# In the token-mixing stage of a hybrid encoder block, TensorE runs transposes and values ahead of the scores in each slot

## The chip, the cores and the metric

The kernel runs on one core of a Trainium2 chip. The metric is device time in microseconds (us) for one launch. TensorE (PE in the profile) multiplies matrices and makes transposes, VectorE (DVE), ScalarE (ACT) and GpSimd (POOL) do elementwise work, SyncE (SP) issues most transfers. Each engine takes its own instructions in order, and they meet through semaphores.

## The reference, cut to what matters

One residual block over 2048 tokens of width 1024. The change lies in the two token mixers, which the kernel runs side by side:

```python
def stick_breaking_attention(q, k, v):        # 8 heads of 64, blocks of 128 queries
    z = einsum(q, k) * dh ** -0.5
    mask = key_pos < q_pos
    log_keep = where(mask, log_sigmoid(-z), 0)
    later = cumsum(log_keep, reverse=True) - log_keep
    a = where(mask, exp(log_sigmoid(z) + later), 0)
    return einsum(a, v)

def gated_delta_rule(q, k, v, g, beta):       # 4 heads of 128, chunks along the tokens
    a = where(strict, beta * (k k^T) * gamma, 0)
    u, w = triangular_solve(I + a, [v * beta, k * beta * exp(g)])
    for each chunk:                           # scan over the state
        v_new = u - w @ state
        o = q_dec @ state + qk @ v_new
        state = state * exp(g_last) + k_dec^T @ v_new
```

Around them: an input projection, output projections with gates, cross attention to a memory, a mixture of experts, and norms. None of these is touched.

## The kernel before

The program is a row of phases. `phase_project` makes the projections, `phase_mix` runs both mixers, then come `phase_merge`, `phase_route`, `phase_experts` and `phase_combine`. Only `phase_mix` (from line 603) is touched, and in it only the order of calls in TensorE's loop body.

`phase_mix` turns a hardware loop over the 8 attention heads. The first seven turns are one loop, the last is written out after it. A turn has NS = 40 slots, numbered n = 0 to 39 here. The same slot also carries a step of the delta rule: each turn does two of its 16 chunks, chunk c = 0 in slots 0 to 19 and c = 1 in slots 20 to 39 (SPREAD = 20). So a slot has an attention part, pipelined over ten slots, and a delta part.

The attention pipeline works on steps (one tile of 128 queries against up to 512 keys). In its slot n TensorE makes the scores of step n+9 into one of two PSUM banks (`C_bank_z`). ScalarE in slot n makes two sigmoids of step n+8 out of such a bank, `C_keep` and then `C_sig`. VectorE scans step n+7 (`C_prod`). GpSimd multiplies the two into the weights of step n+6 (`C_att`). TensorE transposes unit n+2 of the weights into one of two banks (`C_bank_t`). ScalarE copies unit n+1 rounded (`C_a_hi`) and VectorE makes what is left over, its low part (`C_a_lo`). TensorE multiplies unit n with the values (`C_bank_o`).

What holds these parts of TensorE's slot n:

- `scores(n+9)` needs its bank free: both sigmoids of step n+7, made by ScalarE in its slot n-1.
- `transposes(n+2)` needs its bank free: the low part of unit n, made by VectorE in its slot n-1; every fourth one also waits for GpSimd's weights.
- `values(n)` needs that same low part of unit n.
- `delta(n)` needs results of ScalarE and VectorE for the delta rule. In each chunk, slot position 0 makes three products of keys and gates, position 3 four transposes of A (line 822), even positions 4 to 14 a product Y (line 817, `C_d_X,C_d_AT`), odd positions 5 to 15 the products that update X and XT (line 817, `C_d_Y,C_d_XT`), 16 and 17 the new values, the state and the output, 19 a sum of squares (line 894).

ScalarE's slot is `high`, `weights`, then its delta part. VectorE's slot is `scan`, `low_part`, then its delta part. Their order is as written, by hand; no scheduler moves anything. On TensorE the order was scores, transposes, values, delta, save that in slots 0, 16, 28 and 36 (I_FIRST, the first of a block of queries) the values come behind the delta part.

Of the kernel before, what the change touches and what calls it, by code (L numbers as in the profile page):

```python
# [602 lines left out]
def phase_mix(nc, t):  # L603

    with Phase(nc, "C") as ph:
# [5 lines left out]
        NS = len(groups) * TB  # L611
        SCORES, WEIGHTS, SCAN, WEIGH, TURN, SPLIT = 9, 8, 7, 6, 2, 1

        def step(s):
            i, j = groups[(s % NS) // TB]
            return i, j, s % TB, (s % TB + 1) * P if i == j else BLK

        def unit(u):
            i, j = groups[(u % NS) // TB]
            return i, j, u % TB, u % TB * P if i == j else 0  # L620
# [78 lines left out]
        with nc.Block() as block:  # L699
# [58 lines left out]
            def _(pe):  # L758

                def scores(head, s):  # L760
                    i, j, m, w = step(s)
                    if m == 0:
                        pe.wait_ge(k_split, head * NQB + (NQB * (s // NS) + NQB - j))
                        pe.wait_ge(q_split, head * NQB + (NQB * (s // NS) + NQB - i))
                    if s >= NZB:
                        pe.wait_ge(sig_done, head * NS + (s + 1 - NZB))
                        pe.wait_ge(keep_done, head * NS + (s + 1 - NZB))
                    tile_q = q2[:, i * BLK + m * P:i * BLK + (m + 1) * P]
                    keys = slice(j * BLK, j * BLK + w)
                    z = bz[s % NZB]  # L770
                    nc.tensor.matmul(z[:, 0:w], tile_q, k2_hi[:, keys], start=True, stop=False)  # L771
                    last = nc.tensor.matmul(z[:, 0:w], tile_q, k2_lo[:, keys], start=False, stop=i != j)
                    if i == j:
                        last = nc.tensor.matmul(z[:, w - P:w], ident, neg, start=False, stop=True)
                    last.then_inc(z_done, 1)

                def transposes(head, u):
                    i, j, k, q0 = unit(u)
                    if k == 0:
                        pe.wait_ge(att_done, head * NS + (u + TB))  # L780
                    if u >= NTB:
                        pe.wait_ge(a_split, head * NS + (u + 1 - NTB))
                    for m in range(q0 // P, TB):
                        first = BLK - step(u - k + m)[3]
                        last = nc.tensor.transpose(bt[u % NTB][:, m * P:(m + 1) * P],  # L785
                                                   att[(u - k + m) % NATT][:, first + k * P:first + (k + 1) * P], ident)
                    last.then_inc(trans_done, 1)

                def values(head, u):
                    i, j, k, q0 = unit(u)  # L790
                    if u in (0, 8):
                        pe.wait_ge(v_copied, head * NV + (1 if u == 0 else 2))
                    pe.wait_ge(a_split, head * NS + (u + 1))
                    if u in I_FIRST:
                        pe.wait_ge(o_copied, head * NQB + I_FIRST[u])
                    v_tile = j * TB + k
                    whole = u in I_LAST and q0 == 0
                    nc.tensor.matmul(bo[:, q0:BLK], v2[:, v_tile, :], a_hi[u % NTB][:, q0:BLK], start=u in I_FIRST, stop=False)
                    last = nc.tensor.matmul(bo[:, q0:BLK], v2[:, v_tile, :], a_lo[u % NTB][:, q0:BLK], start=False, stop=whole)
                    if u in I_LAST and not whole:  # L800
                        last = nc.tensor.matmul(bo[:, :], nil[:, :], a_hi[u % NTB][:, :], start=False, stop=True)
                    last.then_inc(av_done, 1)
# [24 lines left out]
                def body(head, more):  # L827
# [66 lines left out]
                            nc.tensor.matmul(b3[:, :], ones, o_sq[:, :], start=True, stop=True).then_inc(s["oss_mm"], 1)  # L894

                    for n in range(NS):
                        if more or n + SCORES < NS:
                            scores(head, n + SCORES)
                        if more or n + TURN < NS:
                            transposes(head, n + TURN)  # L900
                        if n not in I_FIRST:
                            values(head, n)
                        delta(n % SPREAD, n // SPREAD)
                        if n in I_FIRST:
                            values(head, n)
# [9 lines left out]
                with pe.Fori(0, SB_HEADS - 1) as head:  # L915
                    body(head, True)
                body(SB_HEADS - 1, False)

            @block.scalar
# [1434 lines left out]
```

## Time and profile before

| | |
|---|---|
| three runs | 3839.48, 3842.02, 3842.48 us; median 3842.02 |
| profiled execution | 3841.6 us, its span 3839.9 us |
| busy over the span | PE 3372.4 us (88%), PE weight loads 2489.1 (65%), DVE 2035.1 (53%), ACT 1755.2 (46%), POOL 846.4 (22%) |
| mean granted TensorE clock | 0.941 of full |
| mixing stage | from about 1110 us to 2150 us of the span |
| one turn (a head) in it | about 132 us: slot 0 begins at 1385.56 us, and again at 1517.22 us |

The span is what the trace covers; the execution's own time is 1.7 us above it. In the timeline a row is an instruction, or neighbours of one kind merged, with its start, its length, engine, line and operation, output and inputs, and how often. In brackets stands the idle time of that engine just before, and who ended it. A matmul's length in the trace overlaps with its neighbour's, so the distance between starts tells what a piece of work takes. A clock of 1.00 in the windows is 2.4 GHz, 0.50 is 1.2 GHz.

### The profile page before, as it was taken

How to read it: one execution, taken by the hardware profiler on the slowest of the kernel's cores; microseconds unless marked ns; L12 is line 12 of the kernel's file. 1: busy time of each engine (PE TensorE's matmuls, PEld its weight loads, DVE VectorE, ACT ScalarE, POOL GpSimd, SP SyncE). 2: the span in 40 equal slices, each digit the busy share in tenths (PEclk: the TensorE clock that was granted, in tenths of full speed). 3: DMA queues.
4: the chain of work that ended last, by engine and by line, in shares of the span. 5: the costliest groups of instructions: out<-in, count | busy, mean ns of one | idle time of the engine just before them, and what ended most of it. 6: DMA issues, size and time to landing. Idle time of an engine off the chain costs nothing. (4 is left out here: it accounts for less than half of the span.)

```text
span 3839.9 us, 49351 instructions
## 1 busy us (share of the span) xinstructions
PE 3372.4 (88%) x15712; PEld 2489.1 (65%) x15712; DVE 2035.1 (53%) x2846; ACT 1755.2 (46%) x3309; POOL 846.4 (22%) x779
## 2 busy tenths in 40 slices
PE   6999999999969888988888699988669999999990
PEld 5777888888857677777777544433346666666660
DVE  5454000000048888888888424344476666666656
ACT  4453100101046767676777402112236666665657
POOL 5111111111124334344434121111001111111110
PEclk9999999999979999999999899999869999999995
DMA  5112221222131122112111341131147676797958
GB/s 186 65 66 74 75 76 66 80 68 76 66 88 28 48 58 48 31 47 54 28 46 30 113 153 66 44 109 44 67 146 282 247 253 238 253 347 254 344 190 355
DMA packets 243116, 471.13 MB, mean 123 GB/s; under 512 B 25728, under 2 KB 104576, under 8 KB 234624
## 3 DMA queue, kind: packets, MB, share of 16 engines
q1 hardware_dynamic: 224224, 400.27, 31.1%
q0 software_dynamic: 18720, 68.54, 4.8%
q8 instruction: 111, 1.82, 0.2%
q14 instruction: 61, 0.50, 0.0%
HBM read 365.89 MB, written 102.89 MB: 122 GB/s over the span
## 5 line engine op out<-in xcount | busy, mean ns | idle before, releaser
L1075 POOL TENSOR_TENSOR C_att<-C_sig,C_prod 128x512 f32<-128x512 f32 (+2 forms) x320 | 337.5, 1061 | 515.8 <-DVE C_prod L1138 406.2
L351 PE MATMUL B_bank_acc<-h_h_hi,B_w_hi 128*128 128x512 f32 x1376 | 371.4, 392 | 0.0
L351 PE MATMUL B_bank_acc<-h_h_hi,B_w_lo 128*128 128x512 f32 x1376 | 368.1, 390 | 0.0
L351 PE MATMUL B_bank_acc<-h_h_lo,B_w_hi 128*128 128x512 f32 x1376 | 368.0, 390 | 0.0
L2053 DVE SCALAR_TENSOR_TENSOR G_gl<-w_wg,G_gf,G_gh 128x512 fp32r<-128x512 f32 x360 | 243.2, 747 | 234.3 <-PE G_bank_g L2134 145.2
L1244 DVE TENSOR_SCALAR C_nil<-all_const 128x128 fp32r<-128x128 f32 x1 | 0.7, 708 | 691.1 <-PEq L78 691.1
L508 ACT ACTIVATE B_cols_area<-B_bank_acc 128x512 f32<-128x512 f32 x128 | 66.1, 605 | 616.4 <-PE B_bank_acc L351 616.4
L2001 ACT ACTIVATE G_gh<-w_wg,G_gf 128x512 fp32r<-128x512 f32 x360 | 226.9, 711 | 201.3 <-PE G_bank_g L2130 104.2
L2161 PE MATMUL G_bank_y<-w_wd,G_aT 128*128 128x512 f32 x704 | 309.5, 593 | 0.0
L351 PEld LDWEIGHTS B_bank_acc<-h_h_hi,B_w_hi 128*128 128x128 f32 x1376 | 258.4, 188 | 56.9 <-issue 3.8
L351 PEld LDWEIGHTS B_bank_acc<-h_h_lo,B_w_hi 128*128 128x128 f32 x1376 | 258.4, 188 | 53.7
L351 PEld LDWEIGHTS B_bank_acc<-h_h_hi,B_w_lo 128*128 128x128 f32 x1376 | 258.4, 188 | 53.6
L1138 DVE TENSOR_TENSOR_SCAN C_prod<-C_keep,C_prod 128x513 f32<-128x513 f32 x192 | 287.4, 1498 | 3.2 <-ACT C_keep L930 2.9
L771 PE MATMUL C_bank_z<-C_k_hi,C_q 128*128 128x512 f32 (+2 forms) x320 | 156.7, 490 | 101.7 <-ACT C_sig L934 89.1
L2053 DVE SCALAR_TENSOR_TENSOR G_ul<-w_wu,G_gf,G_uh 128x512 fp32r<-128x512 f32 x360 | 242.9, 746 | 0.0
L1405 PE MATMUL E_bank_b<-E_oT_in,E_w_out 128*128 128x512 f32 x512 | 233.7, 608 | 0.7 <-issue 0.7
L2161 PEld LDWEIGHTS G_bank_y<-w_wd,G_aT 128*128 128x128 f32 x704 | 130.6, 191 | 147.3 <-issue 147.3
L2001 ACT ACTIVATE G_uh<-w_wu,G_gf 128x512 fp32r<-128x512 f32 x360 | 225.2, 716 | 0.0
L238 POOL CAST B_w_hi<-B_w 128x1024 fp32r<-128x1024 f32 x44 | 49.0, 1113 | 787.1 <-PE B_bank_acc L351 658.8
L785 PE MATMUL C_bank_t<-all_const,C_att 128*128 128x128 f32 x1088 | 191.4, 295 | 28.5 <-DVE C_a_lo L1144 12.4
L1144 DVE TENSOR_TENSOR C_a_lo<-C_bank_t,C_a_hi 128x512 fp32r<-128x512 f32 (+1 forms) x320 | 188.0, 587 | 51.9 <-ACT C_a_hi L942 51.9
L785 PEld LDWEIGHTS C_bank_t<-all_const,C_att 128*128 128x128 f32 x1088 | 140.9, 151 | 82.3 <-DVE C_a_lo L1144 33.7
(333 smaller groups left out, 6626.9 us busy)
## 6 DMA issues: line engine op xcount, KB each, us to landing
w_wg<-in_we_gate_dram SPq DMA_DIRECT2D x64, 1024.0 KB, 6.5
w_wu<-in_we_up_dram SPq DMA_DIRECT2D x64, 1024.0 KB, 7.3
w_wd<-in_we_down_dram SPq DMA_DIRECT2D x32, 2048.0 KB, 10.7
proj_d<-B_cols_area SPq DMA_DIRECT2D x44, 1024.0 KB, 4.4
B_w<-in_w_in_dram SPq DMA_DIRECT2D x44, 512.0 KB, 4.5
E_gates<-proj_d SPq DMA_DIRECT2D x16, 1024.0 KB, 8.0
H_y<-y_d SPq DMA_DIRECT2D x16, 1024.0 KB, 20.6
C_d_qkvT<-proj_d SPq DMA_DIRECT2D x16, 768.0 KB, 5.1
```

Source lines behind the costliest of these rows:

```text
L238: nc.gpsimd.tensor_copy(w_hi[s][:, :, :], w[:, :, :]).then_inc(w_hi_done, 1)
L351: last = nc.tensor.matmul(acc[s][j][:, :], x[s][:, k, :], y[:, k, j * BLK:(j + 1) * BLK], start=(k == 0 and n == 0), stop=(k == KD - 1 and ...
L508: nc.scalar.activation(stage[s][:, j * BLK:(j + 1) * BLK], acc[s][j][:, :], ACT.Copy if kind == SBG else kind).then_inc(staged[s], 1)
L771: nc.tensor.matmul(z[:, 0:w], tile_q, k2_hi[:, keys], start=True, stop=False)
L785: last = nc.tensor.transpose(bt[u % NTB][:, m * P:(m + 1) * P], att[(u - k + m) % NATT][:, first + k * P:first + (k + 1) * P], ident)
L1075: nc.gpsimd.tensor_tensor(att[s % NATT][:, first:BLK], sig[s % NSIG][:, first:BLK], prod[s % NPROD][:, first + 1:BLK + 1], ALU.mult).then_ ...
L1138: nc.vector.tensor_tensor_scan(prod[s % NPROD][:, first:BLK + 1][:, ::-1], keys, keys, carry, ALU.mult, ALU.bypass).then_inc(scan_done, 1)
L1144: nc.vector.tensor_tensor(a_lo[u % NTB][:, q0:BLK], bt[u % NTB][:, q0:BLK], a_hi[u % NTB][:, q0:BLK].bitcast(F32), ALU.subtract).then_inc( ...
L1405: last = nc.tensor.matmul(b[br][:, :], w_out[:, br * HM + k, m * P:(m + 1) * P], oT_in[:, br * HM + k, :], start=(k == 0), stop=(k == HM - 1))
L2001: nc.scalar.activation(hi[:, k, :], w[:, k, :], ACT.Copy, scale=gf[:, k:k + 1]).then_inc(s["gh_ok" if hi is gh else "uh_ok"], 1)
L2053: nc.vector.scalar_tensor_tensor(lo[:, k, :], w[:, k, :], gf[:, k:k + 1], hi[:, k, :].bitcast(F32), ALU.mult, ALU.subtract).then_inc(lo_ok ...
L2161: last = nc.tensor.matmul(by[c][:, :], aT[:, k, :], wd[q][:, k, c * BLK:(c + 1) * BLK], start=(k == 0), stop=(k == KE - 1))
```

## The change

In TensorE's loop body the call that makes the scores moves from ahead of the transposes and values to behind them, and stays ahead of the delta part. Nothing is added or taken away, on TensorE there are as many instructions as before, and the other engines' programs are the same.

```diff
                     for n in range(NS):
-                        if more or n + SCORES < NS:
-                            scores(head, n + SCORES)
                         if more or n + TURN < NS:
                             transposes(head, n + TURN)
                         if n not in I_FIRST:
                             values(head, n)
+                        if more or n + SCORES < NS:
+                            scores(head, n + SCORES)
                         delta(n % SPREAD, n // SPREAD)
                         if n in I_FIRST:
                             values(head, n)
```

TensorE's rows at slots 23 and 24 (lines 785, 798 and 799 are transposes and values, 771 and 772 scores, 822 the transposes of A); - is before, + is the change:

```order
 L798 MATMUL C_bank_o<-C_a_hi1,C_v2 128x512
 L799 MATMUL C_bank_o<-C_a_lo1,C_v2 128x512
+L766 REGISTER_ALU
+L771 MATMUL C_bank_z0<-C_k2_hi,C_q2 128x512
+L772 MATMUL C_bank_z0<-C_k2_lo,C_q2 128x512
 L842 REGISTER_ALU
 L822 MATMUL C_bank_b1<-all_const,C_d_A 128x128 x4
-L766 REGISTER_ALU
-L771 MATMUL C_bank_z1<-C_k2_hi,C_q2 128x512
-L772 MATMUL C_bank_z1<-C_k2_lo,C_q2 128x512
```

The scores of slot 23 (bank 0) now stand between its values and the transposes of A, and those of slot 24 (bank 1) no longer open slot 24.

TensorE's rows at slot 17, where the scores used to stand ahead of the transpose (the last row is the product for the new state):

```order
+L785 MATMUL C_bank_t1<-all_const,C_att3 128x128
+L798 MATMUL C_bank_o<-C_a_hi1,C_v2 128x384
+L799 MATMUL C_bank_o<-C_a_lo1,C_v2 128x384
 L766 REGISTER_ALU
 L771 MATMUL C_bank_z0<-C_k2_hi,C_q2 128x512
 L772 MATMUL C_bank_z0<-C_k2_lo,C_q2 128x512
-L785 MATMUL C_bank_t1<-all_const,C_att3 128x128
-L798 MATMUL C_bank_o<-C_a_hi1,C_v2 128x384
-L799 MATMUL C_bank_o<-C_a_lo1,C_v2 128x384
 L817 MATMUL C_bank_b2<-C_d_vnew,C_d_kd 128x128 x4
```

The transpose and the values now open the slot, and the scores stand next to the state product.

## Rows read from the trace of the kernel before

**Rows 1.** Windows: length, busy us (instructions) by engine, clock, DMA share, GB/s.
```profile
1382.00:1512.00 130.00, 113.16 (x772) 98.02 (x770) 109.50 (x143) 90.99 (x188) 52.05 (x49) 0.93 0.19 46
```

**Rows 2.** Waits of 1120 to 2150 us: us in total, times, longest.
```profile
PEld C_bank_z L771 <- ACT C_sig L934: 99.7, 57, 3.5
PE C_bank_z L771 <- ACT C_sig L934: 88.5, 46, 3.2
...
PEld C_bank_t L785 <- DVE C_a_lo L1144: 32.7, 66, 1.5
...
PE C_bank_t L785 <- POOL C_att L1075: 12.2, 9, 1.8
```

**Rows 3.** Timeline of PE, slots 19 to 24 of one turn.
```profile
1449.43 0.33 PE L771 MATMUL C_bank_z<-C_k_hi,C_q 128*128 128x128 f32 x1 [1.35 <-ACT C_sig L934]
...
1450.59 1.07 PE L894 MATMUL C_bank_b<-C_d_o_sq,all_const 128*128 128x512 f32 x2
...
1459.00 0.63 PE L785 MATMUL C_bank_t<-all_const,C_att 128*128 128x128 f32 x4 [1.14 <-DVE C_a_lo L1144]
...
1463.06 0.80 PE L771 MATMUL C_bank_z<-C_k_hi,C_q 128*128 128x512 f32 x1 [2.98 <-ACT C_sig L934]
...
1464.08 1.06 PE L785 MATMUL C_bank_t<-all_const,C_att 128*128 128x128 f32 x4
...
1465.79 1.06 PE L822 MATMUL C_bank_b<-all_const,C_d_A 128*128 128x128 f32 x4
...
1469.20 1.09 PE L817 MATMUL C_bank_b<-C_d_X,C_d_AT 128*128 128x128 f32 x8
```

**Rows 4.** Timeline of ACT: the sigmoid that slot 23's scores wait for.
```profile
1462.52 0.48 ACT L934 ACTIVATE C_sig<-C_bank_z 128x384 f32<-128x384 f32 x1
```

**Rows 5.** Timeline of DVE: low parts of units 19, 22, 23 and 24.
```profile
1448.44 0.29 DVE L1144 TENSOR_TENSOR C_a_lo<-C_bank_t,C_a_hi 128x128 fp32r<-128x128 f32 x1 [0.69 <-ACT C_a_hi L942]
...
1458.19 0.67 DVE L1144 TENSOR_TENSOR C_a_lo<-C_bank_t,C_a_hi 128x512 fp32r<-128x512 f32 x1
...
1460.86 0.69 DVE L1144 TENSOR_TENSOR C_a_lo<-C_bank_t,C_a_hi 128x512 fp32r<-128x512 f32 x1 [0.74 <-ACT C_a_hi L942]
...
1464.64 0.66 DVE L1144 TENSOR_TENSOR C_a_lo<-C_bank_t,C_a_hi 128x512 fp32r<-128x512 f32 x1
```

**Rows 6.** Timeline of PE, slots 1, 3 and 4 of that turn.
```profile
1392.26 0.50 PE L771 MATMUL C_bank_z<-C_k_hi,C_q 128*128 128x512 f32 x1 [2.63 <-ACT C_sig L934]
...
1400.05 0.80 PE L771 MATMUL C_bank_z<-C_k_hi,C_q 128*128 128x512 f32 x1 [2.92 <-ACT C_sig L934]
...
1402.24 1.08 PE L822 MATMUL C_bank_b<-all_const,C_d_A 128*128 128x128 f32 x4
...
1405.10 1.05 PE L817 MATMUL C_bank_b<-C_d_X,C_d_AT 128*128 128x128 f32 x8
```

**Rows 7.** Timeline of DVE: low part of unit 4.
```profile
1401.86 0.66 DVE L1144 TENSOR_TENSOR C_a_lo<-C_bank_t,C_a_hi 128x512 fp32r<-128x512 f32 x1
```

**Rows 8.** Timeline of PE: slot 17, then slot 33 of the turn.
```profile
1442.84 0.39 PE L771 MATMUL C_bank_z<-C_k_hi,C_q 128*128 128x512 f32 x1
...
1443.58 0.33 PE L785 MATMUL C_bank_t<-all_const,C_att 128*128 128x128 f32 x1
...
1444.11 1.05 PE L817 MATMUL C_bank_b<-C_d_vnew,C_d_kd 128*128 128x128 f32 x8
...
1496.13 0.42 PE L771 MATMUL C_bank_z<-C_k_hi,C_q 128*128 128x384 f32 x1
...
1497.92 1.05 PE L817 MATMUL C_bank_b<-C_d_Y,C_d_XT 128*128 128x128 f32 x8
```

**Rows 9.** Timeline of DVE: low parts of units 17 and 33.
```profile
1443.01 0.52 DVE L1144 TENSOR_TENSOR C_a_lo<-C_bank_t,C_a_hi 128x384 fp32r<-128x384 f32 x1
...
1496.24 0.67 DVE L1144 TENSOR_TENSOR C_a_lo<-C_bank_t,C_a_hi 128x512 fp32r<-128x512 f32 x1
```

**Rows 10.** Windows of 1 us, PE alone: length, PE busy, clock, DMA share, GB/s.
```profile
1462.00:1463.00 1.00, 0.00 (x0) 0.73 0.00 0
...
1469.00:1470.00 1.00, 1.00 (x8) 0.86 0.00 0
```

## The prediction

> **What bounds the kernel now.** Only the mixing stage can change, some 1040 us of eight turns. I read its windows first: in 130 us of a turn TensorE is busy 113 us, VectorE 110 us and ScalarE 91 us [rows 1]. No engine is full, so the length of a turn is set by chains that pass from one to another, with TensorE carrying most. The waits come next: TensorE waits 88.5 us for the second sigmoid, always at the scores that open a slot, in 46 pieces, nearly six a turn [rows 2]. Behind those blocked scores stand transposes and values that may be ready. But the same view has a second line that counts against the change: 66 times, eight a turn, the weight load of a transpose waited for VectorE's low part, half a microsecond each [rows 2]. There the scores ahead of it were the cover. Last I read the timeline of one turn, slot by slot; the others repeat it within a few tenths. One turn's sum, times eight, is the forecast.
>
> **What is moved.** Two or three matmuls per slot, 40 slots, 8 turns: no instruction is added, no queue but TensorE's own is touched, and SP and POOL have nothing moved past. At full clock the scores take about 0.55 us from start to start. In slot 23 at half clock they take 1464.08 - 1463.06 = 1.02 us, and transposes with values 1465.79 - 1464.08 = 1.71 us [rows 3]. At full clock I halve these, to 0.5 to 0.55 and 0.9 to 0.95. ScalarE gets its scores later in the slot by that 0.95 us. It reads them one slot on, behind `high`, so I cost that at nothing; if that cover fails it shows as a wait of ScalarE for TensorE at the sigmoids.
>
> **Gains, slots 19 and 39.** In slot 19 TensorE stands 1.35 us before the scores start at 1449.43, and the sum of squares follows at 1450.59, 1.16 us on [rows 3]. The low part of unit 19 ends at 1448.73 [rows 5]. So transposes and values (0.6 us, they are narrow here) fit in the wait, the scores start where they did, and the sum of squares comes 0.6 us sooner. ScalarE waits for it to go on. Two such slots a turn: 1.2 us.
>
> **Gain, slots 22 to 24.** Slot 22's transposes wait for a low part that ends at 1458.86 [rows 3, 5], and its scores then end by 1460.6, against a need at ScalarE only behind 1463. In slot 23 the low part of unit 23 is there at 1461.55 [rows 5], the sigmoid ends at 1463.00 [rows 4]. Before, scores, transposes and values all followed 1463.06. Now transposes and values take 1461.6 to 1463.3 at half clock, scores end at 1464.3, the transposes of A at 1465.0. Slot 24 must wait for the low part of unit 24, which ends at 1465.30 [rows 5], then needs 1.71 + 1.02 = 2.7 us to the product Y: 1468.0 against 1469.20 [rows 3]. That is 1.2 us. The wait of 2.98 us gives less than half of itself back, since VectorE is next in line.
>
> **Gain, slots 1 to 4.** Waits of 2.63 and 2.92 us stand in slots 1 and 3 [rows 6]. Slot 1 returns nothing: slot 2's transposes and slot 3's scores wait for the same chain of ScalarE (a table load and sigmoids) as before. Slot 3 brings the transposes of A, at 1402.24 before, forward by over a microsecond. But slot 4 then waits for the low part of unit 4, ready at 1402.52 [rows 7]. With 1.5 us of work at full clock or 2.7 us at half, Y comes at 1404.1 to 1405.2, against 1405.10 [rows 6]: gain 1.0 to -0.1. The clock rises in the middle of this slot today, so I take 0.5.
>
> **Losses.** In an odd slot VectorE first copies XT, scans, then makes the low part, and its work lands after TensorE has come to the next slot. In slot 17 the slot starts at 1442.84, the low part ends at 1443.53, the transpose starts at 1443.58 and the state product at 1444.11 [rows 8, 9]. The scores used to fill 0.55 us of that gap; now it is empty and they come behind: the product is 0.55 us late. In slot 33 the slot starts at 1496.13, the low part ends at 1496.91, and the update product starts at 1497.92 [rows 8, 9]; it goes to 1498.8, and 0.85 us is lost (these scores are masked and have a third product). Read the same way, slot 7 loses 0.4, slots 15 and 16 together 0.3, 27 loses 0.15 and 37 0.55. Slots 5 and 13 are late too, but a wait for XT or for the low part stood behind them already. Sum 0.4 + 0.3 + 0.55 + 0.15 + 0.85 + 0.55 = 2.8 us a turn. Slot 26, where transposes wait for GpSimd (12.2 us in nine waits, [rows 2]), I set at nothing: its chain begins with the gain of slot 24. It costs 0.55 us if not.
>
> **Sum.** Gains 1.2 + 1.2 + 0.5 = 2.9, losses 2.8: at today's clock a turn is 0.1 us shorter. The clock is the open term. It falls to 1.2 GHz at about 1462.3, in the wait before slot 23's scores, and is back at about 1469.1 [rows 10]. With the change TensorE works from 1461.6, and scores lie in what was a wait; if it stays at 2.4 GHz, Y comes at 1465.3 + 1.5 = 1466.8, 1.2 us sooner still, of which later waits on VectorE's chain leave some 0.8 us. I take that for half of the turns: 0.1 + 0.4 = 0.5 us a turn, 4 us in all. From the profiled execution's 3841.6 us that gives 3837.6; the median of the runs is 0.4 us higher, so I say 3838.
>
> By the Trainium skill ("TensorE: Matmul & The Clock Gate", Part 1: The HAM clock gate), the array is throttled by default and activity releases it, so work spread into a gap defends the clock; by that rule alone the half above would be all. That a low clock follows waits, the trace shows [rows 3, 10]; that work of this size in them prevents it, no row here shows.
>
> **Rivals.**
> (a) The clock holds, in slots 21 to 24 in every turn and earlier to return in slots 2 to 4. Then gains are 2.9 + 0.8 + 0.5 = 4.2 against 2.8: 1.4 us a turn, 11 us, 3831. For it: the longest wait shrinks from 2.98 us to about 1 us. Against: in slot 2 a wait of nearly 3 us opens between slot 1's scores and the low part of unit 2, and there the drop stays likely.
> (b) Slower: the low part becomes the tie of every odd slot. The 66 waits of the weight load [rows 2] are eight a turn; if each loses its cover at 0.55 us and none is absorbed, losses are 4.4, and with masked scores 5. Against gains of 2.9 that is 2.1 us a turn longer, 17 us, 3859. It decides from losses above 3.9 us a turn (1 us a turn is 8 us). For it: VectorE is 84% busy and scans are longer beside GpSimd's work. Against: several late slots already have a wait behind them.
> (c) Nothing: the chain of ScalarE at the head of each chunk sets the turn, and what TensorE saves or loses is taken up there: 3841 to 3842.
>
> **How the numbers follow.** A measurement of this kernel tells about 0.2% (7.7 us) from no change. The forecast has 0.40 (own range 3834 to 3842), (a) 0.30, (b) 0.15, (c) 0.15. Faster by over 0.2% (below 3834.3): most of (a) and a little of the forecast, 0.33. Slower (above 3849.7): 0.14 from (b). Within: 0.53. The range takes in (a) and the near half of (b): 3826 to 3850.
>
> **What would show it.** Scores should wait for the second sigmoid under 40 us in all, where 88.5 us stood. Waits of transposes for the low part should grow, from half a microsecond at the weight load to 0.6 us and more at the matmul, in slots 5, 7, 13, 15, 17, 33 and 37. The line of the sum of squares should start 0.5 us sooner after the state product. The clock around slot 23 decides between the forecast and (a). Waits for the low part above 60 us in all would speak for (b). It is wrong altogether if ScalarE starts to wait for scores, which I cost at nothing.

## The result, and the profile after

The change takes 3847.1 us, the kernel before on the same chips 3840.5 us (medians of 20 runs each). The ratio is 1.0019, with a 95% interval of 1.0013 to 1.0026: 0.19% slower, some 7 us. The sign of the forecast was wrong; the time lies in its range. The profiled execution took 3848.98 us, against 3841.6 before.

The page's head and first part, of the change:

```profile
span 3847.3 us, 49351 instructions
...
PE 3373.5 (88%) x15712; PEld 2494.1 (65%) x15712; DVE 2027.2 (53%) x2846; ACT 1754.3 (46%) x3309; POOL 846.7 (22%) x779
```

Nothing there tells a difference, and the windows of 130 us of the same kind as [rows 1] say little more. TensorE is busy 110.20 us where it was 113.16, VectorE and GpSimd have some 2 us less, ScalarE 1 us more. The turn is longer, so the same 130 us hold less of it.

```profile
1382.00:1512.00 130.00, 110.20 (x751) 95.05 (x750) 107.70 (x141) 92.12 (x191) 50.10 (x50) 0.95 0.19 46
```

The mean clock is 0.95 where it was 0.93, and the turn is still longer. The waits of 1120 to 2160 us (us in total, times, longest), of the change:

```profile
PEld C_bank_t L785 <- DVE C_a_lo L1144: 129.9, 115, 3.2
PE C_bank_t L785 <- DVE C_a_lo L1144: 107.2, 120, 3.7
...
PE C_bank_t L785 <- POOL C_att L1075: 13.3, 8, 1.9
...
PE C_bank_z L771 <- ACT C_sig L934: 6.0, 15, 0.8
```

The 88.5 us in which scores waited for the second sigmoid [rows 2] are down to 6.0, as the change means them to be. In their place transposes wait 107.2 us for VectorE's low part, 120 times, fifteen a turn. In the same stretch of the kernel before this line reads:

```profile
PE C_bank_t L785 <- DVE C_a_lo L1144: 12.4, 12, 1.6
```

TensorE comes to an operation that opens the slot and isn't ready, as before; only the operation is another.

**Where the time lies.** I measured one turn in each trace between marks that both kernels have, products of the delta rule, and compared the distances between their starts. The turn is the one from 1382.69 us before and from 1385.54 us in the change, the third of the eight. It is not typical everywhere, so the fifth column gives the difference of the means of turns 2 to 7, which have all their marks in the loop.

| from mark to mark | before, us | change, us | difference | mean of turns 2 to 7 | predicted |
|---|---|---|---|---|---|
| sum of squares (slot 39) to transposes of A (slot 3) | 19.55 | 17.84 | -1.71 | -1.29 | |
| to Y (slot 4) | 2.86 | 4.63 | +1.77 | +1.42 | -0.5 with the one above |
| to sum of squares (slot 19) | 45.49 | 46.25 | +0.76 | +0.83 | +0.65 |
| to Y (slot 24) | 18.61 | 16.20 | -2.41 | -1.95 | -1.2, or -2.4 if the clock holds |
| to Y (slot 26) | 7.55 | 9.16 | +1.61 | +1.19 | 0 |
| to sum of squares (slot 39) | 38.09 | 38.97 | +0.88 | +0.91 | +0.95 |
| the turn | 132.15 | 133.05 | +0.90 | +1.12 | -0.5 |

Turns 2 to 8 are 7.5 us longer together, and the profiled spans differ by 7.4. In the compared turn the last stretch, the third and the fourth came out within 0.15 us of a figure in the working. The fourth depends on the turn: before, it took 18.1 to 18.6 us in the four turns in which the clock was low there for some 7 us, and 17.4 to 17.8 us in the four in which it was low for half of that. In the change it takes 16.2 us (16.0 in the last turn). Two places did not come out: slot 26, 1.6 us off, and slots 1 to 4 (the first two stretches together), 0.6 us off. They show in TensorE's timeline of the change (start, length, instruction; in brackets the idle time before it and who ended it), at slot 3's transposes of A, slot 4, slot 17 (transpose and state product), slots 22 to 24, and slot 26:

```profile
1403.38 0.60 PE L822 MATMUL C_bank_b<-all_const,C_d_A 128*128 128x128 f32 x4
...
1405.41 1.09 PE L785 MATMUL C_bank_t<-all_const,C_att 128*128 128x128 f32 x4 [1.44 <-DVE C_a_lo L1144]
...
1408.01 1.48 PE L817 MATMUL C_bank_b<-C_d_X,C_d_AT 128*128 128x128 f32 x8
...
1447.40 0.33 PE L785 MATMUL C_bank_t<-all_const,C_att 128*128 128x128 f32 x1 [0.58 <-DVE C_a_lo L1144]
...
1448.38 1.05 PE L817 MATMUL C_bank_b<-C_d_vnew,C_d_kd 128*128 128x128 f32 x8
...
1462.67 0.63 PE L785 MATMUL C_bank_t<-all_const,C_att 128*128 128x128 f32 x4 [1.82 <-DVE C_a_lo L1144]
...
1465.27 0.66 PE L785 MATMUL C_bank_t<-all_const,C_att 128*128 128x128 f32 x4 [0.82 <-DVE C_a_lo L1144]
...
1469.04 0.66 PE L785 MATMUL C_bank_t<-all_const,C_att 128*128 128x128 f32 x4 [1.14 <-DVE C_a_lo L1144]
...
1470.46 1.05 PE L817 MATMUL C_bank_b<-C_d_X,C_d_AT 128*128 128x128 f32 x8
...
1477.05 1.06 PE L785 MATMUL C_bank_t<-all_const,C_att 128*128 128x128 f32 x4 [1.62 <-POOL C_att L1075]
...
1478.77 0.63 PE L771 MATMUL C_bank_z<-C_k_hi,C_q 128*128 128x512 f32 x1
...
1479.62 1.51 PE L817 MATMUL C_bank_b<-C_d_X,C_d_AT 128*128 128x128 f32 x8
```

In slot 17 the state product starts 0.98 us after the transpose, where it was 0.53 [rows 8]: the scores now stand between. In slots 22 to 24 the wait of 2.98 us is gone, three shorter ones stand there, and transposes take 0.63 to 0.66 us, at full clock, where slot 23's took 1.06 [rows 3]. In slot 26 transposes take 1.06 us, where in the kernel before they took 0.66. The same slot in the timeline of the kernel before:

```profile
1474.02 0.50 PE L771 MATMUL C_bank_z<-C_k_hi,C_q 128*128 128x512 f32 x1
...
1475.79 0.66 PE L785 MATMUL C_bank_t<-all_const,C_att 128*128 128x128 f32 x4 [1.03 <-POOL C_att L1075]
...
1476.75 1.05 PE L817 MATMUL C_bank_b<-C_d_X,C_d_AT 128*128 128x128 f32 x8
```

From Y of slot 24 to the transposes of slot 26 it is 1475.79 - 1469.20 = 6.59 us before, and 1477.05 - 1470.46 = 6.59 us in the change. That these two agree to the hundredth is chance, for before it is 6.6 to 7.3 us in turns 2 to 7, as Y of slot 24 comes sooner or later with the clock. From the transposes of A in slot 23, GpSimd's weights let slot 26 start after 10.0 us in each of these turns before, and after 9.7 to 9.8 us in the change. So all of the loss comes behind them. From transposes to Y it was 0.95 to 0.96 us in every turn, and is 2.57 in this one and 2.53 on the mean of turns 2 to 7. The scores used to fill the front of the time in which GpSimd made the weights; now all of it is empty, 1.62 us, the clock falls at its end, and the scores come behind it. Windows of 1 us, TensorE alone (length, busy, clock, DMA share, GB/s), of the change:

```profile
1463.00:1464.00 1.00, 1.00 (x7) 1.00 0.00 0
...
1467.00:1468.00 1.00, 0.90 (x6) 1.00 0.00 0
...
1477.00:1478.00 1.00, 0.95 (x5) 0.58 0.28 86
1478.00:1479.00 1.00, 1.00 (x4) 0.50 0.07 16
```

The clock is whole through slot 23, where it was low [rows 10], and falls at slot 26. It does so in seven of the eight turns, for some 3.4 us each; the fall of slot 23 is gone in all eight. Over the stage (windows of 1 us from 1120 to 2170 us, each counted as twice what its clock lacks to 1.00) the time at 1.2 GHz is 133 us before and 119 us in the change.

### The profile page after: what moved, and what is told of

It is laid out like the page before. It is cut to its first block and busy times, and to the rows that moved or that the text cites. A ratio compares the mean times of both kernels' runs of the same rounds, so it can differ in the third digit from the quotient of the medians.

```text
span 3847.3 us, 49351 instructions
## 1 busy us (share of the span) xinstructions
PE 3373.5 (88%) x15712; PEld 2494.1 (65%) x15712; DVE 2027.2 (53%) x2846; ACT 1754.3 (46%) x3309; POOL 846.7 (22%) x779
## 3 DMA queue, kind: packets, MB, share of 16 engines
q8 instruction: 111, 1.82, 0.2%
## 5 line engine op out<-in xcount | busy, mean ns | idle before, releaser
L785 PE MATMUL C_bank_t<-all_const,C_att 128*128 128x128 f32 x1088 | 192.3, 295 | 134.8 <-DVE C_a_lo L1144 107.8
L785 PEld LDWEIGHTS C_bank_t<-all_const,C_att 128*128 128x128 f32 x1088 | 128.3, 147 | 191.0 <-DVE C_a_lo L1144 131.0
L942 ACT ACTIVATE C_a_hi<-C_bank_t 128x512 fp32r<-128x512 f32 (+1 forms) x320 | 172.2, 538 | 23.3 <-PE C_bank_o L799 12.5
```

Of the source, the lines that this page charges most:

```text
L942: nc.scalar.activation(a_hi[u % NTB][:, q0:BLK], bt[u % NTB][:, q0:BLK], ACT.Copy).then_inc(a_high, 1)
```

## The experiments

All times are medians, each ratio is to the kernel before on the same chip with its 95% interval. In the other kernels' traces a line number is one or a few higher than in the two above, since lines are added above; `transposes` is L785 here and L786 or L787 there, and L794 in the kernel with the filler. They ran in three groups of four, each group on one chip with the kernel before beside it.

**Kernel slot26_old.** The change, with the old order in slot 26 alone:

```diff
+        BEHIND = set(range(NS)) - {26}
...
                     for n in range(NS):
+                        if n not in BEHIND and (more or n + SCORES < NS):
+                            scores(head, n + SCORES)
...
-                        if more or n + SCORES < NS:
+                        if n in BEHIND and (more or n + SCORES < NS):
                             scores(head, n + SCORES)
```

> The changed kernel (3847.1 us, ratio 1.0019 to the kernel before), but with the scores ahead of the transposes again in slot 26 alone. Theory A (lost cover: the scores used to run while TensorE waited for GpSimd's weights there, and without them the idle stretch of 1.6 us brings the low clock into this slot): Y of slot 26 comes 0.55 us sooner a turn if the clock still falls there, 1.6 us if it does not, so 3834 to 3843 us, ratio 0.998 to 1.001. Theory B (the pipeline as a whole suffers because ScalarE gets its scores later in every slot): one slot of 40 changes nothing, 3847 us, ratio 1.002.

Measured: 3836.8 us, ratio 0.9995 [0.9986, 1.0004]. Its interval lies below that of the change (1.0013 to 1.0026). The timeline of TensorE in slot 26 of this kernel:

```profile
1470.32 0.50 PE L772 MATMUL C_bank_z<-C_k_hi,C_q 128*128 128x512 f32 x1
...
1472.01 0.66 PE L786 MATMUL C_bank_t<-all_const,C_att 128*128 128x128 f32 x4 [0.95 <-POOL C_att L1078]
...
1472.97 1.05 PE L818 MATMUL C_bank_b<-C_d_X,C_d_AT 128*128 128x128 f32 x8
```

From Y of slot 24 it is again 7.55 us to Y of slot 26, and transposes take 0.66 us. On the mean of turns 2 to 7 it is 7.54 us, where the change has 9.12. One pair of scores, moved in one slot, is worth 1.6 us a turn. With slot 26 as it was, no difference from the kernel before is left that the runs can tell; what the other slots win and lose cancels.

**Kernel behind_4_slots.** Scores behind values only where I had counted a gain from it:

```diff
+        BEHIND = {3, 19, 23, 39}
```

> The old order everywhere, but for the scores behind the transposes and values in slots 3, 19, 23 and 39, where TensorE waits for the second sigmoid. Theory A: the gains stay (0.6 us each in 19 and 39, 1 to 1.5 in 3, 1.2 to 2.3 in 23) and no slot loses its cover, so some 3 us a turn, 24 us in all: 3816 us, ratio 0.994, and faster than both kernels. Theory B: four slots of late scores still cost and gain nothing on balance: ratio 1.000 or above.

Measured: 3810.1 us, ratio 0.9923 [0.9909, 0.9936], 6 us less than expected. The waits of this kernel in the mixing stage:

```profile
PE C_bank_t L786 <- DVE C_a_lo L1147: 51.3, 45, 2.1
...
PE C_bank_z L772 <- ACT C_sig L937: 21.2, 25, 2.3
```

The two waits together are 72.5 us, in the change 113.2, before 100.9 (88.5 and the 12.4 us for which transposes waited for the low part). A turn takes about 128.3 us. The gains stay, on the mean of turns 2 to 7: 0.8 us at slots 1 to 4, 0.6 at 19, 1.8 at 22 to 24 and 0.7 at 39. The other slots lose nothing. What the change seeks is worth 0.8% where it is done in four slots, and less than nothing where it is done in forty.

**Kernel behind_8_late_slots.** The other half: scores behind values only where I had read a loss or a tie.

```diff
+        BEHIND = {7, 13, 15, 16, 17, 27, 33, 37}
```

> The old order everywhere, but for the scores behind in slots 7, 13, 15, 16, 17, 27, 33 and 37, where VectorE's low part ends after TensorE has come to the slot. Theory A: pure loss, 0.4 + 0.8 + 0.4 + 0.4 + 0.6 + 0.5 (7, 15 to 17, 13 with no net share, 27, 33, 37), 2.7 us or more a turn: 3862 us, ratio 1.0055. Theory B, by the number of slots moved (8 of 40 with the loss spread evenly): ratio 1.001.

Measured: 3860.4 us, ratio 1.0054 [1.0041, 1.0068]. Mark by mark the compared turn is 2.81 us longer: 0.40 at slot 7, 0.44 at 13 and back at 14, 0.48 at 15, -0.11 at 16, 0.45 at 17, 0.43 at 27, 0.57 at 33 and 0.46 at 37. Elsewhere it is 0.1 us net, though marks around slot 4, where the clock is low, move by up to 0.5 us. The mean of turns 2 to 7 is 2.79 us longer. The cost of a late slot is steady at about 0.45 us, a pair of scores, or 0.57 at slot 33, where they are masked.

**Kernel change_low_part_first.** The change, and VectorE makes the low part ahead of the scan in every slot, to end the wait that now opens TensorE's slots:

```diff
+                        if more or n + SPLIT < NS:
+                            low_part(head, n + SPLIT)
                         if more or n + SCAN < NS:
                             scan(head, n + SCAN)
-                        if more or n + SPLIT < NS:
-                            low_part(head, n + SPLIT)
```

> The changed kernel, and in VectorE's slot the low part ahead of the scan (1.3 us for 512 columns). Theory A: the low part of an odd slot is ready 1.3 us sooner, before TensorE comes to the slot, so the losses of 4.8 us a turn against the gains of 3.9 fall to the 1.5 us of slot 26 or less: about 3 us a turn better than the change, 3823 us, ratio 0.995; waits of transposes for the low part fall from 107 us to under 40. Theory B: no change against the changed kernel, 3847 us. A risk for A: scans and so GpSimd's weights come 0.6 us later, and slot 26 and its like wait longer.

Measured: 3853.0 us, ratio 1.0036 [1.0023, 1.005], which I had wrong. The waits of this kernel:

```profile
DVE C_a_lo L1147 <- ACT C_a_hi L945: 125.4, 101, 2.6
PE C_bank_t L786 <- DVE C_a_lo L1147: 74.3, 63, 3.2
...
PE C_bank_b L818 <- DVE C_d_XT L1215: 34.2, 45, 1.4
...
PE C_bank_b L818 <- DVE C_v L1161: 11.7, 6, 2.0
```

TensorE's wait for the low part is down from 107.2 to 74.3 us. But VectorE now stands 125.4 us at the head of its slot until ScalarE has rounded the unit, with scan and delta step behind it. So the copy XT comes late, and the product of the delta rule waits for that. Its timelines of VectorE and of TensorE at an even slot:

```profile
1484.83 0.69 DVE L1147 TENSOR_TENSOR C_a_lo<-C_bank_t,C_a_hi 128x512 fp32r<-128x512 f32 x1 [1.05 <-ACT C_a_hi L945]
...
1487.23 0.72 DVE L1215 COPY_PREDICATED C_d_XT<-all_const,C_bank_b 128x512 f32<-128x512 uint32 x1
```

```profile
1488.00 1.16 PE L818 MATMUL C_bank_b<-C_d_X,C_d_AT 128*128 128x128 f32 x8 [1.35 <-DVE C_d_XT L1215]
```

The odd slots were 0.4 to 0.8 us sooner, as meant, and the even ones later by more. The order within VectorE's slot is a choice per slot too.

**Kernel change_out_at_10.** The change, with the output step of the delta rule's first chunk six slots later, in slot 30. It is a product on VectorE and, behind it, a product of 2.09 us and a store on GpSimd (line 1099). There it no longer stands ahead of the weights for which slot 26 waits:

```diff
-        TV_AT, R_AT, TK_AT, VN_AT, DS_AT, OSS_AT, OUT_AT = 6, 8, 10, 16, 17, 19, 4
+        TV_AT, R_AT, TK_AT, VN_AT, DS_AT, OSS_AT, OUT_AT = 6, 8, 10, 16, 17, 19, 10
```

> The changed kernel, with the output step of the chunk before (a product on VectorE, one on GpSimd and its store) moved from slot 24 to slot 30, so GpSimd has nothing ahead of the weights that slot 26's transposes wait for. Theory A (the 1.6 us of slot 26 are an empty wait for GpSimd): the wait of 1.6 us goes, and with it the low clock behind it, 2.0 to 2.7 us a turn: 3826 to 3831 us, ratio 0.996 to 0.998. Theory B (slot 26 is only where a deficit of VectorE shows, since VectorE is 83% busy): the wait comes back as one for the low part in slots 27 to 31, at most 0.5 us a turn is won: 3843 us or more.

Measured: 3825.9 us, ratio 0.9963 [0.9949, 0.9977]. GpSimd's timeline of the change shows what stood there:

```profile
1472.21 2.09 POOL L1099 TENSOR_TENSOR C_d_o_out<-C_d_o_out,C_d_zT 128x512 f32<-128x512 f32 x1 [2.81 <-DVE C_d_o_out L1227]
...
1475.89 2.15 POOL L1075 TENSOR_TENSOR C_att<-C_sig,C_prod 128x512 f32<-128x512 f32 x2
```

The weights (1475.89) could start only behind the product and the store. In this kernel's timeline the transposes of slot 26 have no wait:

```profile
1469.86 0.66 PE L786 MATMUL C_bank_t<-all_const,C_att 128*128 128x128 f32 x4
```

From Y of slot 24 to Y of slot 26 it is 6.44 us, 2.7 less than in the change and 1.1 less than before. It is 6.42 to 6.44 us in all seven turns of the loop. The wait was open to removal at its source. That more hung on it in the change than in the kernel before is read from these distances; the edit was not run on the kernel before alone.

**Kernel change_filler_slot26.** Is it the lost cover or the clock that costs 1.6 us? The change, with four matmuls that compute nothing of use inside the wait of slot 26; their result is overwritten by the scores:

```diff
+                def filler(head, s):
...
+                    for _ in range(4):
+                        nc.tensor.matmul(bz[s % NZB][:, 0:w], tile_q, k2_hi[:, j * BLK:j * BLK + w], start=True, stop=True)
...
+                        if n == 26:
+                            filler(head, n + SCORES)
                         if more or n + TURN < NS:
                             transposes(head, n + TURN)
```

> The changed kernel, with four more matmuls of 512 columns ahead of slot 26's transposes, into the bank that this slot's scores overwrite later; they take about 0.9 us of a wait of 1.6 us and compute nothing that is used. Order and waits stay as in the change. Theory A1 (of the 1.6 us lost in slot 26, 1.0 us is the low clock that follows the empty wait): the clock stays at 2.4 GHz there, Y of slot 26 comes 1.0 us sooner: 3839 us, ratio 1.000. Theory A2 (the clock falls whatever fills the wait, or the loss is all order): 3847 us or slightly more, ratio 1.002.

Measured: 3836.4 us, ratio 0.9989 [0.998, 0.9998]. TensorE's timeline of this kernel, and its window of 1 us in the transposes:

```profile
1472.87 1.19 PE L784 MATMUL C_bank_z<-C_k_hi,C_q 128*128 128x512 f32 x4
...
1474.56 0.66 PE L794 MATMUL C_bank_t<-all_const,C_att 128*128 128x128 f32 x4 [0.50 <-POOL C_att L1088]
...
1475.98 1.05 PE L826 MATMUL C_bank_b<-C_d_X,C_d_AT 128*128 128x128 f32 x8
```

```profile
1475.00:1476.00 1.00, 1.00 (x7) 1.00 0.06 16
```

With the wait filled the clock stays at 2.4 GHz and transposes take 0.66 us. From Y of slot 24 to Y of slot 26 it is 8.03 us: 1.13 less than the change's 9.16, and 0.48 more than the 7.55 of slot26_old, where the scores come ahead and all else is as in the change. The means of turns 2 to 7 are 8.02, 9.12 and 7.54. So 1.1 us of slot 26's loss is clock, 0.5 the order itself.

**Kernel change_low_first_7_slots.** The low part ahead of the scan only in the seven slots of VectorE whose low part opens one of TensorE's late slots:

```diff
+        LOW_FIRST = {6, 12, 14, 16, 26, 32, 36}
...
+                        if n in LOW_FIRST and (more or n + SPLIT < NS):
+                            low_part(head, n + SPLIT)
                         if more or n + SCAN < NS:
                             scan(head, n + SCAN)
-                        if more or n + SPLIT < NS:
+                        if n not in LOW_FIRST and (more or n + SPLIT < NS):
                             low_part(head, n + SPLIT)
```

> The changed kernel, with VectorE's low part ahead of its scan only in slots 6, 12, 14, 16, 26, 32 and 36, so where a copy of XT has just been made and the low part is the one that TensorE wants at slots 7, 13, 15, 17, 27, 33 and 37. With it in all slots the kernel got slower (1.0036 against 1.0019 of the change), with updates of odd slots 0.4 to 0.8 us sooner and products of even slots later. Theory A (copy of XT, then scan, then low part is what makes odd slots late): the losses of 0.4 to 0.6 us in the odd slots go and nothing comes in their place: 2.5 us a turn, 3827 us, ratio 0.9965. Rival C (any delay of the scan comes back through the weights on GpSimd or the next copy of XT): at most half of that, 3837 us or more.

Measured: 3803.9 us, ratio 0.9906 [0.9891, 0.9922], more than expected. VectorE's timeline of this kernel around slot 16, then TensorE's at slot 17:

```profile
1428.43 0.74 DVE L1216 COPY_PREDICATED C_d_XT<-all_const,C_bank_b 128x512 f32<-128x512 uint32 x1
...
1429.67 0.54 DVE L1148 TENSOR_TENSOR C_a_lo<-C_bank_t,C_a_hi 128x384 fp32r<-128x384 f32 x1
1430.13 2.45 DVE L1142 TENSOR_TENSOR_SCAN C_prod<-C_keep,C_prod 128x513 f32<-128x513 f32 x2
```

```profile
1430.70 0.28 PE L787 MATMUL C_bank_t<-all_const,C_att 128*128 128x128 f32 x1
...
1431.62 1.05 PE L819 MATMUL C_bank_b<-C_d_vnew,C_d_kd 128*128 128x128 f32 x8
```

The transpose of slot 17 has no wait before it, where it waited 0.58 us in the change. Each of the slots 13, 15, 17, 33 and 37 is 0.7 to 0.8 us shorter than in the change, 7 and 27 0.4 to 0.5. Those add up to 4.7 us. In the compared turn slot 4 gained 1.6 us and slot 26 1.15 us besides, with the low clock gone from both. That isn't so in every turn: on the mean of turns 2 to 7 the two gained 1.0 and 0.7 us.

**The combinations.** Three edits that each moved a wait away, put together; and the kernel before with the low part first in the same seven slots, to see whether that edit needs the change.

> The old order with the scores behind in slots 3, 19, 23 and 39 (ratio 0.9923 to the kernel before), and the output step of the chunk before in slot 30 in place of 24. Theory A: the wait for GpSimd in slot 26 (1 to 1.6 us) goes, so 8 to 12 us less: 3800 us, ratio 0.990. Theory B: it comes back as a wait for the low part: 3810 us, ratio 0.992.

> The changed kernel with both edits: VectorE's low part ahead of the scan in seven slots (alone 0.9906 to the kernel before) and the output step in slot 30 (alone 0.9963, 2.7 us a turn in slot 26 against the change). Theory A (the losses of the change sit in separate slots and add up): 1 to 2.7 us a turn less than 3804 us: 3783 to 3796 us, ratio 0.985 to 0.988. Rival (the chains of VectorE and ScalarE now set the turn, what one edit saves the other has already): 3802 us, 0.990.

> The scores behind in slots 3, 19, 23 and 39 only, with the same two edits of VectorE and the output step. Without the low part first it had 0.9894. Theory A: where scores still open the slot they covered most of the low part's delay, so the edit brings 0.1 to 0.3 us in some slots, 1 us a turn at most: 3793 us, ratio 0.987.

> The kernel before, with VectorE's low part ahead of the scan in the seven slots and nothing else. Theory A (in the old order the scores cover the delay of the low part but for 0.1 to 0.2 us, so a sooner low part finds TensorE still busy with scores): at most 1.5 us a turn, 3828 us, ratio 0.997 to 1.000, against 5.4 us a turn that the same edit brought the change. Rival C (the low part's place is worth the same in either order): 3797 us, ratio 0.989.

> As the changed kernel with both edits, but the scores ahead again in slots 2, 4, 22 and 24, where TensorE waits for the low part behind ScalarE's gate functions and the low part did not move. Theory A: the scores fill 0.5 us of each of those waits, and the products of slots 4 and 24 come 0.5 us sooner each, more where the low clock would have slowed them: 8 us less than with the scores behind in all slots, 0.983 to 0.986. If the low clock in slots 2 to 4 eats it: the same as there.

| kernel | scores behind values in | low part first | output step | us | ratio to before |
|---|---|---|---|---|---|
| change | all slots | - | 24 | 3847.1 | 1.0019 [1.0013, 1.0026] |
| behind_4_slots | 3, 19, 23, 39 | - | 24 | 3810.1 | 0.9923 [0.9909, 0.9936] |
| four_slots_out_at_10 | 3, 19, 23, 39 | - | 30 | 3800.9 | 0.9894 [0.9879, 0.9909] |
| change_low_first_7_slots | all | 7 slots | 24 | 3803.9 | 0.9906 [0.9891, 0.9922] |
| change_low7_out10 | all | 7 slots | 30 | 3795.3 | 0.9887 [0.9872, 0.9902] |
| change_but_4_low7_out10 | all but 2, 4, 22, 24 | 7 slots | 30 | 3791.6 | 0.9868 [0.9853, 0.9883] |
| four_low7_out10 | 3, 19, 23, 39 | 7 slots | 30 | 3787.4 | 0.9862 [0.9847, 0.9877] |
| before_low7 | none | 7 slots | 24 | 3822.4 | 0.9951 [0.9938, 0.9965] |

Two of these expectations were missed. The low part first was to bring the kernel before at most 1.5 us a turn and brought 2.3, between the theory (0.997) and its rival (0.989). It was to bring four_slots_out_at_10 at most 1 us a turn and brought 1.7. For change_low7_out10 and change_but_4_low7_out10 the runs don't tell the theory from its rival.

The lowest time, of four_low7_out10, is 53 us or 1.4% below the kernel before. Its page, and then its waits:

```profile
span 3784.0 us, 49351 instructions
```

```profile
PE C_bank_t L787 <- DVE C_a_lo L1148: 51.8, 48, 2.1
...
PE C_bank_z L773 <- ACT C_sig L938: 19.9, 22, 2.2
```

Two readings. First, the change depends on VectorE's order. The low part first brings the change 43 us (3847.1 to 3803.9) and the kernel before 18 us: in the old order the scores covered much of what the edit removes. So with the low part first in seven slots, moving the scores in all forty is worth 18 us (3822.4 to 3803.9), with intervals apart, where without it the same move costs 7 us. The four chosen slots are 37 us better than all forty with neither other edit, 25 us with the output step moved (3825.9 to 3800.9), and 8 us with both (3795.3 to 3787.4), where the intervals overlap.

Second, the gains don't add. Moving the output step is worth 21 us to the change, 9 us to behind_4_slots and 9 us to change_low_first_7_slots, the last two with intervals that touch or overlap. On the mean of turns 2 to 7 it saves 2.7, 1.0 and 2.0 us from Y of slot 24 to Y of slot 26. In behind_4_slots there was less to save; in change_low_first_7_slots 0.9 us of the 2.0 is lost again at slot 4 and 0.4 at slot 28. Why it is lost there no run separates. The step from change_low7_out10 to change_but_4_low7_out10 (4 us) isn't settled by these runs.

## Why the prediction was wrong, by its own steps

**Right: slots 19 and 39.** Predicted 0.6 us each; measured 0.60 and 0.70.

**Right in mechanism, sized too small: slots 22 to 24.** 1.2 us at the old clock and 1.2 more if it holds; measured 2.41 in the compared turn and 1.95 on the mean of turns 2 to 7, and the clock held in every turn. The low parts end when the working said, and the next wait is VectorE's. I had given the held clock only half of the turns, and took 0.8 of its 1.2 us, so 1.6 us went into the sum.

**Right: the losses in odd slots.** Predicted 2.8 us a turn. behind_8_late_slots, which leaves only these (and 13 and 16), gave 2.81. The pieces differ by up to 0.3 us, and that they add up so well is in part luck: slot 33 was 0.57 and not 0.85, slot 27 0.41 to 0.43 and not 0.15. Slot 13 lost 0.46 us and slot 14 gave it back, the wait behind it that had been read there; slot 5, read the same way, lost 0.2 us.

**Right: ScalarE does not wait for scores.** The last condition did not come about; the wait rows show no such line.

**Wrong: slot 26.** "Slot 26, where transposes wait for GpSimd (12.2 us in nine waits, [rows 2]), I set at nothing: its chain begins with the gain of slot 24." The first half of the reason holds: the transposes start no later behind slot 24 than before (6.59 us in the compared turn of both kernels). It says when the transposes start. It does not say what stands behind them: Y of slot 26 comes behind transposes, values and now scores. The scores had been work done inside that wait. This is the same reading that I made for the late slots and left out for the one whose wait ends with GpSimd. Set at nothing, it measured 1.6 us from transposes to Y, and 1.2 from Y to Y on the mean of turns 2 to 7. The fallback of 0.55 us, with 0.48 measured, was a third of the truth, for the other 1.1 us is the clock.

**Wrong: slots 1 to 4, taken at 0.5 us.** Measured 0.06 us the other way, at the lower end of the 1.0 to -0.1 that stood beside it, and 0.13 us the other way on the mean of turns 2 to 7. The transposes of A came 1.71 us sooner, and slot 4's transposes then stood 1.44 us before the low part of unit 4, and ran at half clock. A window of the change in slot 4:

```profile
1405.00:1406.00 1.00, 0.59 (x3) 0.74 0.65 123
```

The clock fell a second time there. I had assumed that it was rising in slot 4 as before, and would gain from being earlier. In four of the other turns it does not fall again but is still low. Where only slot 3 of these has its scores behind, in behind_4_slots, the two stretches are 0.8 us shorter than before; which points to the scores moved in the slots around it.

**The clock as a term.** The larger part of both misses has one root, for slot 26 by the filler kernel, for slot 4 as read from lengths alone. I treated the clock as something that falls or holds in slot 23, and gave a gain for it. The trace shows that it goes with where TensorE stands empty, and that the change moves this place. It went from slot 23 to slot 26, and in the compared turn nearly all of rival (a)'s bonus (1.2 us) was handed back two slots on (1.1 us). By the Trainium skill ("Perfetto Trace Analysis", Matmul Optimizations) the engine scales its power with utilization, so matmuls should run back to back in batches. Filler matmuls in slot 26's wait bear that out, at 1.1 us for the stretch behind them. I had weighed a rule of this kind at slot 23 alone; it asked as much for slot 26.

**The sum.** Forecast -0.5 us a turn. Slot 26 adds 1.6, slots 1 to 4 add 0.55, the full clock gain at slot 23 takes off 0.8, and the pieces of 19, 39 and the odd slots come to within 0.1 of what was said. That is +0.9 in the compared turn. By the means of turns 2 to 7 slot 26 adds 1.2, slots 1 to 4 add 0.6, the clock at slot 23 takes off 0.35 and the other two stretches add 0.15: +1.1. The rivals: (a) happened at slot 23 in full, and was still not what decided; (b), where every odd slot is tied, did not happen, since 13 was made up in slot 14 and 5 lost only 0.2 us; its sign was right, its mechanism was not. The line that should tell (b), waits for the low part above 60 us, showed 107 us without (b) being true: a total of waits does not tell which of them had a wait behind it.

## What to carry to other kernels

When work moves out of the head of a slot, list every slot whose opening operation waits, whoever ends that wait, and ask what used to run inside it: the cost per slot was a steady 0.45 us, and it was dear only where the clock fell behind the stretch left empty. Then choose per slot: the same edit gave 0.9923 in four slots and 1.0019 in forty. And look at the wait that comes to the front, here the low part behind a scan: the Trainium skill ("Perfetto Trace Analysis", Optimization Strategy) has one find the gaps, name what blocks, and make those dependencies start sooner, and doing that in seven slots was worth more to the change than the change had cost.

## What the runs showed that I had not expected

- **The clock's fall moves.** It left slot 23 in all eight turns and came up at slot 26 in seven, behind waits of 1.60 to 1.87 us, while the three waits of 1.82, 0.82 and 1.14 us in slots 22 to 24 passed at 1.00. In the eighth turn slot 26 waited 1.78 us in the change and 1.77 before, and transposes took 0.66 us, full clock, in both. The length of one wait does not tell whether it falls; what tells them apart stays open.
- **Matmuls of no use made the kernel faster.** Four of them a turn, in one wait, gave 3836.4 us against 3847.1 for the change, and the two ratios' intervals lie apart.
- **A higher clock with a longer time.** The stage spent 14 us less at 1.2 GHz in the change and took 7 us longer. The mean clock does not rank two orders of the same work.
